# Turning the attention probabilities by VectorE blocks and a DRAM round trip, with the latent attention begun in the last gate group

**Profiler page.** The page is one execution under the profiler, slowest core; times in us unless marked ns, Lnnn a source line. Parts: engine busy times, 40 slices in busy tenths (PEclk is TensorE's granted clock), DMA queues, the critical chain, the costliest instruction groups (busy, mean ns, idle before and its releaser), DMA issues.

```text
span 1295.5 us, 14712 instructions
## 1 busy us (share of the span) xinstructions
PE 1286.6 (99%) x5944; PEld 1074.5 (83%) x5944; DVE 750.7 (58%) x758; ACT 605.4 (47%) x703; POOL 82.6 (6%) x130
## 2 busy tenths in 40 slices
PE   9999999999999999999999999999999999999997
PEld 8888888888888888888888888888888888888886
DVE  6676566645666667665656564444455656554543
ACT  6645444545445435445444444333344444443443
POOL 0100000000220011010101010000001111100000
PEclk9999999999999999999999999999999999999999
DMA  9656645556664478676777776666567777866563
GB/s 331 241 184 208 209 151 194 169 176 192 193 193 150 137 267 263 214 254 204 242 240 247 239 246 207 195 195 193 191 206 243 241 242 241 273 183 210 196 191 118
DMA packets 76228, 274.37 MB, mean 212 GB/s; under 512 B 9592, under 2 KB 9600, under 8 KB 75520
## 3 DMA queue, kind: packets, MB, share of 16 engines
q1 hardware_dynamic: 67104, 243.04, 58.1%
q0 software_dynamic: 8048, 28.34, 7.0%
q10 hardware_dynamic: 1008, 2.05, 0.5%
HBM read 259.75 MB, written 13.64 MB: 211 GB/s over the span
## 4 chain that ended last, share of the span: by engine, by line
PE 99%; DVE 0%; ACT 0%; DVEq 0%; POOL 0%; issue 0%; ACTq 0%; POOLq 0%
PE bank L617 28%; PE bank L619 28%; PE bank L618 28%; PE bank L537 8%; PE bank L542 4%; PE bank L691 1%; PE bank L731 1%; PE bank L679 0%; PE bank L663 0%; PE bank L665 0%; PE bank L666 0%; PE bank L693 0%; PE bank L715 0%; PE bank L522 0%; DVE resid L1399 0%; DVE final L1408 0%
## 5 line engine op out<-in xcount | busy, mean ns | idle before, releaser
L1078 DVE TENSOR_TENSOR hl<-raw,hl 128x1024 fp32r<-128x1024 f32 x455 | 558.9, 1234 | 487.7 <-ACT hl L843 486.9
L843 ACT ACTIVATE hl<-raw 128x1024 fp32r<-128x1024 f32 x455 | 479.6, 1058 | 595.5 <-PE bank L619 547.5
L617 PE MATMUL bank<-hl,hn_hl 128*128 128x512 f32 x512 | 199.3, 389 | 0.0
L619 PE MATMUL bank<-hl,hn_hl 128*128 128x512 f32 x512 | 199.2, 389 | 0.0
L618 PE MATMUL bank<-hl,hn_hl 128*128 128x512 f32 x512 | 199.2, 389 | 0.0
L617 PE MATMUL bank<-hl,u_hl 128*128 128x512 f32 x512 | 199.2, 389 | 0.0
L618 PE MATMUL bank<-hl,u_hl 128*128 128x512 f32 x512 | 199.2, 389 | 0.0
L619 PE MATMUL bank<-hl,u_hl 128*128 128x512 f32 x512 | 199.2, 389 | 0.0
L617 PE MATMUL bank<-hl,x_hl 128*128 128x512 f32 x320 | 125.8, 393 | 0.0
L619 PE MATMUL bank<-hl,x_hl 128*128 128x512 f32 x320 | 124.7, 390 | 0.0
L618 PE MATMUL bank<-hl,x_hl 128*128 128x512 f32 x320 | 124.6, 389 | 0.0
(11 more groups left out here) (193 smaller groups left out, 1158.4 us busy)
## 6 DMA issues: line engine op xcount, KB each, us to landing
raw<-weights SPq DMA_DIRECT2D x455, 512.0 KB, 3.9
turn_rows<-blocks POOLq DMA_DIRECT2D x22, 512.0 KB, 3.2
turned<-turn_rows POOLq DMA_DIRECT2D x88, 128.0 KB, 4.5
x_rows<-x_n POOLq DMA_DIRECT2D x2, 1024.0 KB, 10.5
resid<-x_n POOLq DMA_DIRECT2D x1, 2048.0 KB, 8.5
x_in<-x_t SPq DMA_DIRECT2D x3, 512.0 KB, 8.1
cum_k<-cum_rows POOLq DMA_DIRECT2D x1, 1024.0 KB, 7.3
gain_rows<-final_gain SPq DMA_DIRECT2D x1, 1024.0 KB, 4.6
```

The costliest lines, as they stand in the source:

```text
L617: nc.tensor.matmul(ps, tile[:, k, 0, tok], high, start=k == 0, stop=False)
L619: return nc.tensor.matmul(ps, tile[:, k, 1, tok], high, start=False, stop=k == WIDE_SLABS * gr.units - 1)
L843: nc.scalar.activation(hl[:, slot, 0], raw[:, slot], ACT.Copy).then_inc(unit_hi, 1)
L1078: nc.vector.tensor_tensor(hl[:, slot, 1], raw[:, slot], hl[:, slot, 0].bitcast(F32), ALU.subtract).then_inc(unit_split, 1)
```

**Starting point.**

- time, median of 3 (lowest, highest): 1297.7 us (1297.57, 1297.82)
- the profiled execution: time; span: 1297.51 us; 1295.5 us
- TensorE busy (mean granted clock 0.999 of full): 1286.6 us, 99% of the span
- share of TensorE in the chain that ended last: 99%
- VectorE busy; ScalarE busy; GpSimd busy: 750.7 us (58%); 605.4 us (47%); 82.6 us (6%)
- TensorE waits listed by the trace: 1.3 us, one at the start
- its weight load's wait for `prob` at the first transposes: 0.4 us
- VectorE splitting a unit (line 1078): 455 x 1234 ns
- ScalarE rounding a unit (line 843): 455 x 1058 ns
- VectorE block turn of 128 x 1024 (line 1231): 16 x 1245 ns
- the six-piece `prob_t` copy on ScalarE (line 879): 8 x 793 ns

**Reference program.**

```python
xn = rmsnorm(h, attn_norm[l])
proj = xn @ w_in[l]
y_mla = mla_branch(proj, q_norm[l], w_uq[l], kv_norm[l], w_ukv[l], cos, sin) @ w_mla_branch[l]
y_fox = fox_branch(proj, f_bias) @ w_fox_branch[l]
gates = jax.nn.sigmoid(proj[..., OFF_G:])
g_mla, g_fox = gates[..., :D_MODEL], gates[..., D_MODEL:]
h = h + (g_mla * y_mla + g_fox * y_fox) @ w_out[l]
hn = rmsnorm(h, mlp_norm[l])
u = jnp.square(jax.nn.relu(hn @ w_up[l]))
h = h + u @ w_down[l]
return rmsnorm(h, final_norm)

# both branches, per block of 128 queries
s = jnp.einsum('bhqd,bhkd->bhqk', q_blk, k, preferred_element_type=jnp.float32) * scale
if cum is not None:                       # the forgetting branch
    s = s + c_blk[..., :, None] - cum[:, :, None, :]
s = jnp.where(mask, s, -jnp.inf)
p = jax.nn.softmax(s, axis=-1)
o = jnp.einsum('bhqk,bhkd->bhqd', p.astype(v.dtype), v)
```

**Change tried.** The six TensorE transposes of each of the eight head pairs, the wait for them and the ScalarE copy to `prob_t` are gone. VectorE turns `prob` in 32 x 32 blocks right after the normalization into `prob_blocks`; GpSimd issues a store of that to DRAM and four loads that put the blocks in their places in one of two `prob_t` buffers. `mix` waits for the loads and reads `prob_t` with runs of 32 elements. The fox scores and mixes keep their places. The latent keys and values are made ahead of gate group 7, the latent scores 0 and 1 stand before and within gate group 7, scores 2 and 3 in the middle of groups 0 and 1 of the fox projection, and the mixes at the end of gate group 7, at the end of projection group 0, and in the middle of groups 2 and 3. The buffers of the rotary queries shrink to one of each and move.

```diff
--- before.py
+++ after.py
@@ -95,17 +95,14 @@
         short("uq_nope", g, pair)
-    add("gates", 5, TOKEN, KT // WIDE_SLABS, this)
-    short("uq_rope", 0, 6)
-    short("ukv_k", 0, 4)
-    short("ukv_k", 1, other, shares_unit=True)
-    add("gates", 6, TOKEN, KT // WIDE_SLABS, this)
-    short("uq_rope", 1, 4)
-    short("ukv_k", 2, 6)
-    short("ukv_k", 3, other, shares_unit=True)
+    for g in range(2):
+        add("gates", 5 + g, TOKEN, KT // WIDE_SLABS, this)
+        short("uq_rope", g, 6)
+        short("ukv_k", 2 * g, 4)
+        short("ukv_k", 2 * g + 1, other, shares_unit=True)
+        add("ukv_v", g, TOKEN, KKV // WIDE_SLABS, 6)
     add("gates", 7, TOKEN, KT // WIDE_SLABS, this)
-    add("ukv_v", 0, TOKEN, KKV // WIDE_SLABS, other)
-    add("ukv_v", 1, TOKEN, KKV // WIDE_SLABS, 6)
+    state["main"] ^= 1
     for name in ("y_fox", "y_mla"):
@@ -157,6 +154,12 @@
+SCORES_IN = {("gates", 0): 1, ("gates", 1): 2, ("gates", 2): 3,
+             ("gates", 7): 5, ("y_fox", 0): 6, ("y_fox", 1): 7}
@@ -167,11 +170,10 @@
         middle = gr.u0 + gr.units // 2 - 1
-        if gr.name in ("gates", "y_fox") and gr.g < 4:
-            pair = gr.g if gr.name == "gates" else 4 + gr.g
-            after(middle, "turned", pair)
-            if gr.g < 3:
-                after(middle, "scored", pair + 1)
+        if (gr.name, gr.g) in SCORES_IN:
+            after(middle, "scored", SCORES_IN[gr.name, gr.g])
+        if gr.name == "y_fox" and gr.g >= 2:
+            after(middle, "mixed", 4 + gr.g)
         if (gr.name, gr.g) in TURN_NO:
@@ -185,8 +187,12 @@
             after(gr.last - (gr.units == 1), "group", gr)
-        if gr.name in ("gates", "y_fox") and gr.g < 4:
-            after(gr.last, "mixed", pair)
+        if gr.name == "gates" and gr.g < 4:
+            after(gr.last, "mixed", gr.g)
+        elif gr.name == "gates" and gr.g == 7:
+            after(gr.last, "mixed", 4)
+        elif gr.name == "y_fox" and gr.g == 0:
+            after(gr.last, "mixed", 5)
         elif gr.name == "fv" and gr.g == 1:
@@ -235,7 +241,7 @@
-def program(nc, stream, x_t, x_n, consts, gains, final_gain, cum_rows, turn_rows, out_n):
+def program(nc, stream, x_t, x_n, consts, gains, final_gain, cum_rows, prob_rows, turn_rows, out_n):
     sbuf0 = (nc.sbuf_base + 511) // 512 * 512
@@ -255,7 +261,7 @@
     prob = at("prob", o + 19 * kib, 2, 3, P)
-    prob_t = at("prob_t", o + 22 * kib, 2, 3, P)
+    prob_t = [at(f"prob_t{i}", o + offset * kib, 4, 2, 3, 32) for i, offset in enumerate((22, 15))]
     full = at("full", o + 9 * kib, TB, WIDE)
@@ -264,8 +270,6 @@
     x_rows = at("x_rows", B, TB, D)
-    qr_z = at("qr_z", B + 16 * kib, 2, 2, T)
-    qr_swap = at("qr_swap", B + 20 * kib, 2, 2, T)
     fq = at("fq", B, HEADS, T)
@@ -290,6 +294,8 @@
     cum_k = at("cum_k", C + 24 * kib, HEADS, T)
+    qr_z = at("qr_z", C + 28 * kib, 2, T)
+    qr_swap = at("qr_swap", C + 30 * kib, 2, T)
     hn_hl = at("hn_hl", C, KT, 2, T, dt=F32R)
@@ -306,7 +312,8 @@
     qr = at("qr", E + 15 * kib, HEADS // 2, T)
-    assert sbuf0 + E + 19 * kib <= nc.sbuf_usable_end, (sbuf0 + E + 19 * kib, nc.sbuf_usable_end)
+    prob_blocks = at("prob_blocks", E + 19 * kib, 2 * 3 * P)
+    assert sbuf0 + E + 22 * kib <= nc.sbuf_usable_end, (sbuf0 + E + 22 * kib, nc.sbuf_usable_end)
@@ -361,9 +368,10 @@
         exp_done = sem("exp_done")
-        prob_ready = sem("prob_ready")
-        transposed = sem("transposed")
-        prob_t_ready = sem("prob_t_ready")
+        normalized = sem("normalized")
+        prob_turned = sem("prob_turned")
+        prob_stored = sem("prob_stored")
+        prob_in = sem("prob_in")
         mixed = sem("mixed")
@@ -470,14 +478,35 @@
+            def take_probs(n):
...
+                rows, run = prob_rows[n % 2], 2 * 3 * 32
+                pool.wait_ge(prob_turned, n + 1)
+                pool.dma_start(rows, prob_blocks[:]).then_inc(prob_stored, 16)
+                pool.wait_ge(prob_stored, 16 * (n + 1))
+                if n:
+                    pool.wait_ge(prob_in, 4 * 16 * n)
+                if n >= 2:
+                    pool.wait_ge(mixed, n - 1)
+                for q in range(4):
+                    pool.dma_start(prob_t[n % 2][32 * q:32 * q + 32].rearrange("p a h k j -> p a (h k j)"),
+                                   rows[:, run * q:run * q + run].rearrange("(a p) e -> p a e", a=4)
+                                   ).then_inc(prob_in, 16)
...
+            for n in range(4):
+                take_probs(n)
...
                 table = lambda c: cst[:, c:c + T].unsqueeze(1).broadcast_to([P, 2, T])
-                nc.gpsimd.tensor_tensor(qr_swap[:, g], qr_swap[:, g], table(C_SIN), ALU.mult).then_inc(pool_step, 1)
-                nc.gpsimd.tensor_tensor(qr_z[:, g], qr_z[:, g], table(C_COS), ALU.mult).then_inc(pool_step, 1)
+                nc.gpsimd.tensor_tensor(qr_swap[:], qr_swap[:], table(C_SIN), ALU.mult).then_inc(pool_step, 1)
+                nc.gpsimd.tensor_tensor(qr_z[:], qr_z[:], table(C_COS), ALU.mult).then_inc(pool_step, 1)
                 pool.wait_ge(pool_step, 2 * (g + 1) + 1)
-                nc.gpsimd.tensor_tensor(qr[:, 2 * g:2 * g + 2], qr_z[:, g], qr_swap[:, g],
+                nc.gpsimd.tensor_tensor(qr[:, 2 * g:2 * g + 2], qr_z[:], qr_swap[:],
                                         ALU.add).then_inc(query_rope_ready, 1)
...
+            for n in range(4, 8):
+                take_probs(n)
@@ -654,6 +683,9 @@
                     pe.wait_ge(query_rope_ready, 1 + i // 2)
+                    if i == 0:
...
+                        pe.wait_ge(summed, BY["ukv_k", 2].n + 1)
                     pe.wait_ge(summed, BY["ukv_k", i].n + 1)
@@ -666,46 +698,30 @@
-            def transposes(i, branch):
...
-                done = i + 4 * (branch == "mla")
-                pe.wait_ge(prob_ready, done + 1)
-                if branch == "mla" and i == 0:
-                    pe.wait_ge(token_out, BY["ukv_v", 1].n + 1)
-                if done:
-                    pe.wait_ge(o_split, done)
-                for hh in range(2):
-                    for piece in range(3):
-                        last = nc.tensor.transpose(bank[:, 6 + hh, piece * P:piece * P + P],
-                                                   prob[:, hh, piece], cst[:, C_IDENT:C_IDENT + P])
-                last.then_inc(transposed, 1)
...
                 v = v_fox if branch == "fox" else v_mla
-                if branch == "fox" and i == 0:
-                    pe.wait_ge(token_out, BY["fv", 1].n + 1)
-                pe.wait_ge(prob_t_ready, i + 4 * (branch == "mla") + 1)
+                n = i + 4 * (branch == "mla")
+                if i == 0:
+                    pe.wait_ge(token_out, BY["fv" if branch == "fox" else "ukv_v", 1].n + 1)
+                if n:
+                    pe.wait_ge(o_split, n)
+                pe.wait_ge(prob_in, 4 * 16 * (n + 1))
                 for hh in range(2):
...
                     nc.tensor.matmul(bank[:, 6, hh * T:hh * T + T], v[:, 0, cs],
-                                     prob_t[:, hh, 0:2].rearrange("p b q -> p (b q)"), start=True, stop=False)
+                                     prob_t[n % 2][:, :, hh, 0:2].rearrange("p a k j -> p k a j"),
+                                     start=True, stop=False)
                     last = nc.tensor.matmul(bank[:, 6, hh * T + P:hh * T + T], v[:, 1, cs],
-                                            prob_t[:, hh, 2], start=False, stop=True)
+                                            prob_t[n % 2][:, :, hh, 2], start=False, stop=True)
                 last.then_inc(mixed, 1)
-            def attend(name, tile, branch):
...
-                scores(0, branch)
-                for i in range(4):
-                    gr = BY[name, i]
-                    wait_for_banks(gr)
-                    token_units(gr, tile, last=gr.units // 2)
-                    transposes(i, branch)
-                    if i < 3:
-                        scores(i + 1, branch)
-                    token_units(gr, tile, first=gr.units // 2)
-                    mix(i, branch)
+            def halves(name, g, tile, between):
+                gr = BY[name, g]
+                wait_for_banks(gr)
+                token_units(gr, tile, last=gr.units // 2)
+                between()
+                token_units(gr, tile, first=gr.units // 2)
@@ -755,7 +771,12 @@
             pe.wait_ge(scaled, BY["fk", 3].n - SCALED0 + 1)
-            attend("gates", x_hl, "fox")
+            scores(0, "fox")
+            for i in range(3):
+                halves("gates", i, x_hl, lambda: scores(i + 1, "fox"))
+                mix(i, "fox")
+            token_group(BY["gates", 3], x_hl)
+            mix(3, "fox")
             token_group(BY["gates", 4], x_hl)
@@ -764,10 +785,15 @@
                 key_groups(BY["ukv_k", 2 * g], BY["ukv_k", 2 * g + 1], ckv_hl)
-            token_group(BY["gates", 7], x_hl)
-            for g in range(2):
                 token_group(BY["ukv_v", g], ckv_hl)
```

(37 more changed lines are left out.)

**Predicted.** The prediction took TensorE, busy for 99%, to bound the kernel everywhere. Its terms summed as 1297.7 - 5.6 (transposes and wait gone) + 0.3 (new wait) = 1292.4 us, range 1291.2 to 1295.2.

**Effect.** The edit hardly moved the run time (-0.42%).

The changed kernel takes 1292.36 us (median of 6; 1291.64 to 1292.65) against 1297.72 us before (median of 6; 1297.57 to 1297.89). The ratio is 0.9958 with a 95% interval of 0.9948 to 0.9968: 5.4 us, or 0.42%, faster.

A forecast was written before the change was run, and what follows sets the result against it.

The forecast's parts named there:

- The size of a pair's transposes: Eight head pairs on TensorE: removing six transposes each saves 0.65 us per pair, 5.2 us for eight.
- The wait ahead of the first transposes: TensorE, ahead of the first transposes: the wait for the first probabilities, about 0.4 us, goes too.
- The new wait at the first latent scores: Latent scores 0: TensorE may wait for the keys' sum, needed one unit after their product; 0.3 us.
- VectorE's slack: Tightest place, gate group 0: with the added turn the split unit ends about 193.8, wanted near 194.5; 0.7 us spare.
- The rival: Latent softmaxes and fox gates: VectorE's eight turns (7.5 us) show as TensorE waits, 1299.6 us; slower had chance 0.05.
- The landing of the loads: First round trip through memory: 3.2 + 4.5 us plus issue of four loads, from 192.6 landing near 201 to 203.
- it lands in time: First fox mix: loads land near 201 to 203 us, before the mix comes at about 205.5 us.
- The order of the latent attention: Latent branch: a mix follows its scores by more than 20 us, as time for the round trip.

**Why the prediction was right, and which of its terms were not.**

**The cause.** TensorE is the bound throughout (busy for 99% of the span before and after), and the change takes 48 transposes off it. That is the gain. With six transposes per pair put back on TensorE, that nobody waited for, and everything else of the change kept, the kernel took 1297.70 us: the same as the kernel before beside it (1297.86 us, ratio 0.9999, interval 0.9990 to 1.0008), against 1292.36 us with the change. With the new order of the latent attention but the transposes left on TensorE it took 1297.62 us (ratio 0.9999). So neither the ScalarE copy that went nor the order gave any of the 5.4 us.

**The size of a pair's transposes.** The prediction took the spacing of starts, 0.65 us for six, and not their listed 6.6 us over 48 (0.82 us for six). That was right to 0.02 us: over the four fox pairs TensorE's way from the first scores to the end of the last mix fell from 100.45 to 97.78 us, 0.67 us per pair, and the transposes put back for nobody cost 5.34 us, again 0.67 us for each of the eight. The most is the pair with no scores behind its transposes: there the group cost 22.58 us split in two around them and costs 21.90 us whole.

**The wait ahead of the first transposes was mis-sized.** The prediction counted 0.4 us for a wait for the first probabilities. That is the idle time of a weight load, and it stands ahead of the first latent transposes, at 404.93 us, and not ahead of the first fox ones. The weight load and the matmuls there, in the kernel before:

```profile
404.93 0.64 PEld L679 LDWEIGHTS bank<-cst,prob 128*128 128x128 f32 x6 [0.43 <-DVE prob L1210]
```

```profile
404.54 0.39 PE L619 MATMUL bank<-hl,o_fox 128*128 128x512 f32 x1
404.94 0.87 PE L679 MATMUL bank<-cst,prob 128*128 128x128 f32 x6
405.65 0.39 PE L665 MATMUL bank<-kn,qn 128*128 128x128 f32 x2
```

In the matmuls it is a spacing of 0.40 us where the stream's is 0.23, and 0.71 us for the six transposes where the next pairs take 0.66: 0.22 us in all. The term is half of what was counted. At the first fox transposes nothing was lost: the half group ahead of them took 11.12 us before and after.

**The new wait at the first latent scores was right.** It was forecast at 0.3 us. TensorE's spacing there is 0.43 us where the stream's is 0.23, and 0.30 us where it is 0.22 a step later: 0.28 us in all. The same spacing of 0.43 us stands in the kernel with the new order and the transposes left on TensorE, and none where the latent scores come after the last gate group.

**That the sum came out to 0.04 us is in part luck.** The transposes were worth 5.3 us and not 5.2, and the wait ahead of them 0.2 us and not 0.4, so that two small errors nearly cancel. The measured terms add up: 5.34 + 0.22 - 0.28 = 5.28 us, against 5.30 us by which TensorE's way through the attention fell (277.64 to 272.47 us from the first scores to the first matmul behind the attention, and 0.13 us because the slow start behind the last mix now lies within that stretch). Two further differences of the profiled executions cancel, and no run here explains them: 0.21 us more ahead of the first scores, and 0.22 us less behind TensorE's last matmul (7.94 to 7.72 us).

**VectorE's slack was right, and nearly used up.** Predicted were 0.7 us to spare at the tightest place, with the scores ahead of the next unit at 193.4 us; by the trace before they would start at 193.58, which makes 0.9 us. Measured were 0.9 us: the turn took 0.98 us (forecast 0.93), the next unit was ready at 194.0, and TensorE took it at 194.91. With every turn done twice, 7.8 us more of VectorE time, the kernel took 1293.20 us, 0.8 us more, all of it at the first two fox pairs. The rival, that VectorE's turns show one for one on TensorE (1299.6 us), falls by this, and so does its reason: the latent softmaxes, which stand closer together, lost nothing even then.

**The landing of the loads was mis-sized.** The prediction had the first round trip land near 201 to 203 us. It landed at 205.1 and the mix started at 206.03. The store was issued at 193.18 and not at 192.6, and was shorter than assumed (2.8 us, forecast 3.2). But the four loads are issued one after another over 2.2 us, and each lands later than the one before, from 4.9 to 7.2 us after its issue, where 4.5 was assumed for all; why they land so is not shown. The step "it lands in time" held by 0.9 us, and by the forecast it would have been 2.5 us or more; with the turn done twice the same mix waited 0.4 us for the loads.

**The order of the latent attention is a condition of the gain.** The prediction said only that in the new order a latent mix follows its scores by over 20 us, which holds (24.6 us at the first: 375.19 to 399.80). With the round trip kept and the latent scores and mixes in their old places the first latent mix waited 2.2 us for the loads, and the kernel took 1294.08 us: 1.7 us of the 5.4 are lost (2.2 us by the traces). The trip from the end of the scores to landed probabilities took 16.1 us there, and the old places left 13.7 us.

The Trainium skill, in "VectorE: DVE Perf Modes", section "Rules for kernel authors", says to turn a 128 x 128 tile on TensorE where PSUM will do as the destination. Here the runs disagree for a kernel that TensorE bounds: leaving the 48 transposes there costs the 5.4 us, and the block turn with a round trip through memory is the faster way although every step of it takes longer.

**What to carry to other kernels.**

Where one engine is busy for 99%, as here, move to an idle engine or to the DMA queues even work that they do more slowly, and price it by the spacing of starts on the busy engine, not by listed durations. The gain holds as long as there is slack in two places, which can be estimated from the trace beforehand: how long after its producer the result is wanted, and how far ahead the helping engine runs. Move the producer earlier where the first is short, even if that order gives nothing by itself. And look up where a listed wait stands, and what the spacing of the matmuls there says of it, before it is counted: 0.43 us of idle weight load were 0.22 us of TensorE here.

**What the hardware showed beyond that.**

- Four loads issued back to back on GpSimd's queue, 96 KB each with 768-byte runs, do not land alike: 4.9 us for the first and 7.2 for the last in gate group 0, up to 9.1 us for one of the second pair, and 4.0 to 4.2 us for the four of the first latent pair in the kernel with the latent attention in its old places. The median over all 32 is 5.4 us, and 4.5 us in that other kernel. What makes the difference is not shown.
- The Trainium skill, in "DMA: Bandwidth & Descriptors", section "Anatomy of one DMA — SWDGE (gpsimd) path", gives a fit for one DMA issued by GpSimd of about 2.0 us and bytes / 436e3 us. For the 384 KB store that is an estimate of 2.9 us, and the trace agrees with 2.8. For a 96 KB load it would be 2.2 us, and the trace has a median of 5.4; the measurement decides.
- A transpose of 128 x 128 float32 is listed with 272 ns, but six of them take 0.65 us of TensorE, 0.11 us each, at a granted clock of 1.00 (181 to 206 us).
